# A hybrid decoder block on eight cores: the out-projection weight in sixteen pieces, and the pooling and query sums moved to the end of the second pair of chunks

## The chip, the cores and the metric

The kernel runs on the 8 cores of one Trainium2 chip. All cores run the same program. Each core owns 128 of the 1024 tokens and writes their output rows; the cores do not talk to one another. The metric is device time in microseconds (us) of the slowest core.

## The reference, cut to what matters

```python
hn = modulate(rms_norm(h, norm_mix_gain), sh_m, sc_m)          # adaLN: six vectors from c @ w_ada
u, qkv, z, b, a = split(hn @ w_in)                             # 256 + 3*768 + 768 + 6 + 6 columns
y_pool = rms_norm(einsum(trailing means of u (2/4/8/16) - u, w_pool)) * pool_scale
q, k, v = split(silu(causal_conv4(qkv)))                       # 6 heads of 128, q and k l2-normalised
y_gdn = rms_norm(gated_delta_rule(q, k, v, g(a), sigmoid(b)), o_gain) * silu(z)
h = h + gt_m * (concat(y_pool, y_gdn) @ w_out)                 # w_out: 1024 x 1024 float32
hn = modulate(rms_norm(h, norm_ffn_gain), sh_f, sc_f)
h = h + gt_f * ((silu(gate) * up) @ w_down)                    # gate, up = split(hn @ w_gate_up)
out = rms_norm(h, norm_final_gain)
```

The gated delta rule is a recurrence over the sequence. In chunks it needs, for each chunk and head, the product of the keys with themselves, weighted by decays, the inverse of a unit triangular matrix made of it, and a state of 128x128 that passes from chunk to chunk.

## The kernel before, in words

All data is float32. Every core computes the recurrence over a window of eight chunks of 128 tokens that ends with its own tokens; so the key and value projections and the recurrence are done for 1024 tokens, and queries, z, the pooling mixer, the out-projection and the FFN for the core's own 128. There is no scheduler: each engine has its own program written out in order, and semaphores (`s_...`) tie them. A wait holds all that stands behind it on its engine. SyncE (SP) issues nearly all loads, in one fixed order.

The program has three stages. First the norm, the modulation vectors and the projections (`window_project`, `small_project`, `z_project`), up to about 250 us. Then the recurrence, in four pairs of chunks: `first_pair()` for chunks 0 and 1, and one pass of the loop `for c0 in range(0, NCH, 2)` for each of (2, 3), (4, 5) and (6, 7). Last, from about 455 us, the own tokens' outputs, the out-projection (`out_project`, L2045), and the FFN.

A pair goes like this. TensorE makes the key products of both chunks (`kk`, into PSUM banks 0 to 3), transposes keys (`keys`), and multiplies keys by the state (`k_state`). VectorE's `key_products(cc)` copies an identity into `Uq`, multiplies the key products by the decay matrix `Em` into `NA`, copies four masked blocks of `NA` into `Uq` (`masked`, L1353, four COPY_PREDICATED), and transposes (L1377). Then come six levels of the block inverse, `lv` 1 to 6, for both chunks in turn: `level_x` on TensorE (L1882), a copy of its result by ScalarE (L952: `Xq`, at level 6 `Xh`), `level_y` on TensorE, and `level_t` on VectorE. Between the levels stand the state work of the pair before (`v_new`, `state_delta`, `k_state`) and preparations of the next pair: `decay_args` on TensorE (L1797), `decay_exp` on ScalarE (L870, into `Em`), and on GpSimd (POOL) `rk_tri` (L709), `decay` (L718, `Em` times `rkt`), `decay_weights` (L697). At level 5 ScalarE also copies the diagonal blocks (`diagonal`, L961 and L964).

`keep_clock(b, n)` issues n matmuls of 512 columns (L1594) whose result nobody reads.

The own sums (`own_sums`, L1841 and L1845) are twelve records of one column for the squares of the queries, and the pooling mixer's product with `w_pool`. They stand at the end of `first_pair` on TensorE, ahead of the second pair's `kk`. They need the late queries (`late_q` on ScalarE: Silu L854, Square L856). ScalarE then squares the pooling product (L989, `s_pss`), and VectorE's `own_sums_read` (L1310 to L1313), between `key_products(2)` and `key_products(3)`, copies the results out of PSUM bank 4 and signals `s_ssr`. TensorE waits for `s_ssr` ahead of `k_state(0)`, which writes bank 4. `own_gains` on VectorE (L1320 to L1330) uses the results at level 4 of the second pair.

The out-projection weight `wo` (4 MB) is loaded over the keys and values of chunks 0 to 5, by one DMA (L593), once these are dead. SP waits for `s_ks`, `s_kk` and `s_vtr` (L590 to L592). Behind it on SP stand the loads of the gate/up weight, `g_load` (L578), the first with a wait for the state of chunk 5.

## Time and profile before

| | us |
|---|---|
| runs: lowest, median, highest (3 runs) | 595.21, 597.61, 602.8 |
| the profiled execution: its time | 595.09 |
| its spans: slowest core (core 0), fastest core (core 4) | 593.5, 581.9 |
| TensorE busy on core 0 | 526.4 (89%) |
| VectorE, ScalarE, GpSimd busy on core 0 | 381.8, 217.7, 197.2 |
| chain that ended last: TensorE, DMA, VectorE, issue, ScalarE | 64%, 10%, 8%, 7%, 6% |

The profile is of one execution. The tables are of core 0, the slowest, unless a row says otherwise. The busy share of TensorE counts `keep_clock` too, so a busy TensorE may be one that only waits. An idle time with "issue" behind it is one in which the engine waited for nothing that the profile shows. The queue q8 in the DMA tables carries instructions.

### The profile page before, as it was taken

To read this page: it belongs to the slowest core of one execution; us is meant where nothing else is said; L and a number is where in the kernel's file an instruction comes from. 1 tells how busy PE (TensorE), PEld (TensorE's weight loads), DVE (VectorE), ACT (ScalarE), POOL (GpSimd) and SP (SyncE) were. 2 spreads that over 40 slices of the span, in tenths; PEclk is the share of its full clock that TensorE was granted. 3 is DMA by queue.
4 is the path that set the end of the run, shared out by engine and by line. 5 is a ranking of instruction groups with operands and counts; after the bars stand their busy time and mean duration, and the time that the engine had idled before them with its cause. 6 is when DMAs were issued, how large, how long until landed. Compare 5 with 4: busy or idle time off the path is not lost.

```text
span 593.5 us, 15073 instructions; the slowest of 8 cores (581.9 to 593.5 us)
## 1 busy us (share of the span) xinstructions
PE 526.4 (89%) x6095; PEld 411.3 (69%) x6095; DVE 381.8 (64%) x624; ACT 217.7 (37%) x311; POOL 197.2 (33%) x133
## 2 busy tenths in 40 slices
PE   0989999999898998988987899999879879999993
PEld 0558778888686887866765667767667637888882
DVE  2578438578966889692547546547424438988944
ACT  3354332323240332513250142151116218866822
POOL 8845614302441677651353052050002820000000
PEclk9999978999898999879988989999979999999998
DMA  8988324544555663013200000000075869999420
GB/s 223 305 288 264 117 72 137 147 142 146 155 196 167 205 208 130 2 56 103 76 2 1 5 4 2 5 3 2 4 285 181 308 211 269 348 340 385 158 107 36
DMA packets 18376, 85.98 MB, mean 145 GB/s; under 512 B 2116, under 2 KB 2820, under 8 KB 13060
## 3 DMA queue, kind: packets, MB, share of 16 engines
q1 hardware_dynamic: 17312, 83.43, 42.7%
q10 hardware_dynamic: 772, 1.51, 0.9%
q8 instruction: 49, 0.80, 0.6%
q0 software_dynamic: 224, 0.08, 0.3%
q14 instruction: 19, 0.16, 0.1%
HBM read 84.49 MB, written 0.52 MB: 143 GB/s over the span
## 4 chain that ended last, share of the span: by engine, by line
PE 64%; DMA 10%; DVE 8%; issue 7%; ACT 6%; POOL 3%; SPq 1%; DVEq 0%; ACTq 0%; POOLq 0%
PE ps L1690 11%; PE ps L1882 8%; PE ps L1804 7%; PE ps L1594 7%; PE ps L2085 6%; DMA w_raw<-w_in 5%; DMA ada_mw<-w_adam 5%; PE ps L2115 4%; PE ps L2090 3%; PE ps L1744 3%; PE ps L1656 2%; PE ps L2045 2%; PE ps L1852 2%; POOL w_lo L682 1%; ACT Um L964 1%
## 5 line engine op out<-in xcount | busy, mean ns | idle before, releaser
L682 POOL TENSOR_TENSOR w_lo<-w_raw,w_hi 128x1024 fp32r<-128x1024 f32 x26 | 67.8, 2618 | 119.3 <-ACT w_hi L821 119.3
L1594 PE MATMUL ps<-ones,tri 128*128 128x512 bf16 x212 | 62.7, 420 | 7.7 <-ACT Um L964 2.8
L821 ACT ACTIVATE w_hi<-w_raw 128x1024 fp32r<-128x1024 f32 x26 | 27.5, 1058 | 97.3 <-DMA w_raw<-w_in 97.3
L1690 PE MATMUL ps<-hn_hi,w_lo 128*128 128x512 f32 x160 | 54.8, 425 | 0.4 <-POOL w_lo L682 0.4
L952 ACT ACTIVATE Xq<-ps 128x192 f32<-128x192 f32 x40 | 13.2, 331 | 111.9 <-PE ps L1882 111.9
L1206 DVE SCALAR_TENSOR_TENSOR ada_acc<-ada_w,cols,ada_acc 128x1024 f32<-128x1024 f32 x28 | 49.2, 1756 | 5.2 <-DMA ada_w<-w_ada 2.4
L1690 PE MATMUL ps<-hn_lo,w_hi 128*128 128x512 f32 x160 | 51.6, 405 | 0.0
L1690 PE MATMUL ps<-hn_hi,w_hi 128*128 128x512 f32 x160 | 51.1, 401 | 0.0
L1137 DVE SCALAR_TENSOR_TENSOR acc<-ps,cols,acc 128x1023 f32<-128x1023 f32 (+2 forms) x36 | 46.1, 1279 | 3.6
L1535 DVE TENSOR_TENSOR g_lo<-g_raw,g_hi 128x2048 fp32r<-128x2048 f32 x20 | 44.9, 2286 | 3.9 <-ACT g_hi L926 3.9
L1594 PEld LDWEIGHTS ps<-ones,tri 128*128 128x128 bf16 x212 | 19.4, 107 | 27.5 <-issue 17.9
L926 ACT ACTIVATE g_hi<-g_raw 128x2048 fp32r<-128x2048 f32 x20 | 37.2, 1916 | 0.0
L1690 PEld LDWEIGHTS ps<-hn_lo,w_hi 128*128 128x128 f32 x160 | 31.4, 197 | 7.2
L1690 PEld LDWEIGHTS ps<-hn_hi,w_lo 128*128 128x128 f32 x160 | 30.6, 199 | 8.2 <-issue 3.0
L1690 PEld LDWEIGHTS ps<-hn_hi,w_hi 128*128 128x128 f32 x160 | 31.2, 195 | 7.1
L2085 PE MATMUL ps<-g_lo,h2n_hi 128*128 128x512 f32 x88 | 34.4, 391 | 1.9 <-ACT h2n_hi L1030 1.5
L697 POOL TENSOR_TENSOR slg_hi<-tri,gl_hi 128x768 fp32r<-128x768 f32 x8 | 11.8, 1469 | 71.4 <-PE ps L1797 71.4
L1882 PEld LDWEIGHTS ps<-Tq,NA 32*32 32x32 f32 x1728 | 20.9, 108 | 20.9 <-issue 20.6
L791 POOL TENSOR_TENSOR fstat<-fstat,mhalf 128x1 f32<-128x1 f32 x1 | 0.6, 551 | 103.6 <-DVE fstat L1504 103.6
L2085 PE MATMUL ps<-g_hi,h2n_hi 128*128 128x512 f32 x88 | 34.3, 389 | 0.0
L1882 PE MATMUL ps<-Xq,Uq 32*32 32x32 f32 x1632 | 25.1, 195 | 7.3 <-issue 7.3
L1882 PEld LDWEIGHTS ps<-Xq,Uq 32*32 32x32 f32 x1632 | 21.1, 107 | 12.9 <-issue 11.9
(275 smaller groups left out, 1183.5 us busy)
## 6 DMA issues: line engine op xcount, KB each, us to landing
g_raw<-w_gu SPq DMA_DIRECT2D x22, 1024.0 KB, 10.3
ada_w<-w_ada SPq DMA_DIRECT2D x32, 512.0 KB, 5.0
w_raw<-w_in SPq DMA_DIRECT2D x26, 512.0 KB, 5.3
d_raw<-w_down SPq DMA_DIRECT2D x11, 1024.0 KB, 8.6
ada_mw<-w_adam SPq DMA_DIRECT2D x8, 1024.0 KB, 13.8
hn_f<-x_t SPq DMA_DIRECT2D x8, 512.0 KB, 11.1
wo<-w_out SPq DMA_DIRECT2D x1, 4096.0 KB, 14.8
gate_m<-b_ada ACTq DMA_DIRECT2D x1, 512.0 KB, 5.4
```

The source lines that it names most:

```text
L682: g.tensor_tensor(w_lo[slot(t)][:, :, :], w_raw[slot(t)][:, :, :], w_hi[slot(t)][:, :, :].bitcast(F32), ALU.subtract).then_inc(s_wlo, 1)
L821: a.activation(w_hi[slot(t)][:, :, :], w_raw[slot(t)][:, :, :], ACT.Copy).then_inc(s_whi, 1)
L926: a.activation(g_hi[h % GH][:, :, :], g_raw[h % GS][:, :, :], ACT.Copy).then_inc(s_ghi, 1)
L1137: last = v.scalar_tensor_tensor(out=dst[:, back:SEQ], in0=src[:, 0:SEQ - back], scalar=conv_col(j, HEADS + n), in1=dst[:, back:SEQ], op0=A ...
L1206: v.scalar_tensor_tensor(out=ada_acc[:, :], in0=ada_w[q % AW][:, :], scalar=ccol, in1=ada_acc[:, :], op0=ALU.mult, op1=ALU.add).then_inc(s ...
L1535: v.tensor_tensor(g_lo[h % GS][:, :, :], g_raw[h % GS][:, :, :], g_hi[h % GH][:, :, :].bitcast(F32), ALU.subtract).then_inc(s_glo, 1)
L1594: t_.matmul(ps[:, b, :], tri[:, :].bitcast(BF16)[:, 0:P], ones[:, :].bitcast(BF16).unsqueeze(1).to_broadcast([P, 2, 2 * P]), start=True, s ...
L1690: last = t_.matmul(ps[:, bank + b, :], w[slot(t)][:, k, :], h[:, k, b * HALF:(b + 1) * HALF], start=(k == 0 and i == 0), stop=(k == KT - 1 ...
L1804: last = t_.matmul(ps[:, b, n * P:(n + 1) * P], lhs(h), rhs(h), start=True, stop=True)
L1882: return t_.matmul(ps[row:row + size, b, col:col + size], lhs, rhs, start=True, stop=True)
L2085: t_.matmul(ps[:, 2 + j % 3, :], h2n_hi[:, half * KH + n, :], w[:, n, :], start=(half == 0 and i == 0), stop=False)
L2115: last = t_.matmul(ps[:, 6 + b, :], h[j % 2][:, n, :], w[j % len(w)][:, n, b * HALF:(b + 1) * HALF], start=(j == 0 and n == 0 and i == 0), ...
```

## The change

It has two parts.

The load of `wo` is cut into sixteen pieces of 128x512 (256 KB), issued by SP one behind the landing of the other: each piece but the first waits for the count of all before it. Six may go when the first two chunks' keys and values are dead, six more after chunk 3, the last four after chunk 5, which is where the one load stood. The out-projection waits for all sixteen.

The own sums go from the end of the first pair to the end of the second on TensorE, VectorE and ScalarE, from bank 4 to bank 5, and the root on GpSimd from behind chunk 3 to behind chunk 5. `own_gains` goes to the third pair. The wait for `s_ssr` goes ahead of `keys(4)`. In the first pair `decay_args(3)` is issued at level 6, ahead of that level's `keep_clock` and products, and not after them; six `keep_clock` matmuls at the end of the pair go. On ScalarE `decay_exp(2)` comes behind the diagonal copies, `decay_exp(3)` behind level 6, and `late_q` last.

```diff
-            sy.wait_ge(s_ks, 2 * 6)
-            sy.wait_ge(s_kk, 2 * 6)
-            sy.wait_ge(s_vtr, 2 * 6)
-            sy.dma_start(wo[:, :, :], w_out.rearrange("(k p) n -> p k n", p=P)).then_inc(s_wo, 16)
+            for done, ks in ((2, range(0, 3)), (4, range(3, 6)), (6, range(6, KT))):
+                sy.wait_ge(s_ks, 2 * done)
+                sy.wait_ge(s_kk, 2 * done)
+                sy.wait_ge(s_vtr, 2 * done)
+                for k in ks:
+                    for b in range(2):
+                        if k or b:
+                            sy.wait_ge(s_wo, 16 * (2 * k + b))
+                        r = slice(b * HALF, (b + 1) * HALF)
+                        sy.dma_start(wo[:, k, r], w_out[k * P:(k + 1) * P, r]).then_inc(s_wo, 16)
...
-                if cc == 3:
+                if cc == 5:
                     pool.wait_ge(s_pms, 1)
...
                     if c0 == 0 and lv == LEVELS - 1:
+                        decay_exp(3)
                         late_q()
-                        decay_exp(2)
-                        decay_exp(3)
+                    if c0 == 2 and lv == LEVELS - 1:
                         act.wait_ge(s_pmm, 1)
                         a.activation(pooled[:, :, :].rearrange("p t n -> p (t n)"),
-                                     ps[:, 4, 0:POOL_W], ACT.Square,
+                                     ps[:, 5, 0:POOL_W], ACT.Square,
                                      accum_out=pstat[:, 0:1]).then_inc(s_pss, 1)
...
                     if lv == Q_LEVELS:
                         for cc in pair:
                             diagonal(cc)
+                        if c0 == 0:
+                            decay_exp(2)
...
                 key_products(c0)
-                if c0 == 2:
-                    own_sums_read()
                 key_products(c0 + 1)
...
+                if c0 == 2:
+                    own_sums_read()
...
-                    if lv == 5:
-                        decay_args(2)
+                    if lv in (5, 6):
+                        decay_args(lv - 3)
...
-                decay_args(3)
-                keep_clock(0, 6)
-                own_sums()
...
+                if c0 == 4:
+                    pe.wait_ge(s_ssr, 1)
                 keys(c0)
-                if c0 == 2:
-                    pe.wait_ge(s_ssr, 1)
                 k_state(c0 - 2)
...
+                if c0 == 2:
+                    pe.wait_ge(s_exp, 2 * 5 + 1)
+                    own_sums()
...
-            pe.wait_ge(s_wo, 16)
+            pe.wait_ge(s_wo, 16 * 2 * KT)
```

How the instructions stand on ScalarE from the last diagonal copy of the first pair to the first copy of the second, before (the number behind a name is its buffer):

```order
L964 ACTIVATE Um_165<-Uq_183 32x6x32 x4
L952 ACTIVATE Xh_188<-ps 64x384
L952 ACTIVATE Xh_189<-ps 64x384
L854 ACTIVATE qT<-qT 128x384
L856 ACTIVATE qsq<-qT 128x768
L870 ACTIVATE Em_176<-ps 128x384 x2
L870 ACTIVATE Em_177<-ps 128x384 x2
L989 ACTIVATE pooled,pstat<-ps 128x256
L952 ACTIVATE Xq_184<-ps 128x192
```

and with the change:

```order
L970 ACTIVATE Um_165<-Uq_183 32x6x32 x4
L876 ACTIVATE Em_176<-ps 128x384 x2
L958 ACTIVATE Xh_188<-ps 64x384
L958 ACTIVATE Xh_189<-ps 64x384
L876 ACTIVATE Em_177<-ps 128x384 x2
L860 ACTIVATE qT<-qT 128x384
L862 ACTIVATE qsq<-qT 128x768
L958 ACTIVATE Xq_184<-ps 128x192
```

The exponentials of chunk 2 (`Em_176`) now stand ahead of the level 6 copies, those of chunk 3 behind them, and the late queries' two activations behind both.

TensorE over the same place, before:

```order
L1882 MATMUL ps<-Th_187,NA_179 64x64 x6
L1594 MATMUL ps<-ones,tri 128x512 x4
L1882 MATMUL ps<-Um_164,Xh_188 64x64 x6
L1882 MATMUL ps<-Um_165,Xh_189 64x64 x6
L1797 MATMUL ps<-slg_hi,below_r 128x384
L1797 MATMUL ps<-slg_lo,below_r 128x384
L1797 MATMUL ps<-slg_hi,below_r 128x384
L1797 MATMUL ps<-slg_lo,below_r 128x384
L1594 MATMUL ps<-ones,tri 128x512 x6
L1841 MATMUL ps<-ones,qsq 128x1 x6
L1845 MATMUL ps<-wpb,pooled 128x128 x2
L1804 MATMUL ps<-kv 128x128 x12
```

and with the change:

```order
L1890 MATMUL ps<-Th_187,NA_179 64x64 x6
L1805 MATMUL ps<-slg_hi,below_r 128x384
L1805 MATMUL ps<-slg_lo,below_r 128x384
L1805 MATMUL ps<-slg_hi,below_r 128x384
L1805 MATMUL ps<-slg_lo,below_r 128x384
L1602 MATMUL ps<-ones,tri 128x512 x4
L1890 MATMUL ps<-Um_164,Xh_188 64x64 x6
L1890 MATMUL ps<-Um_165,Xh_189 64x64 x6
L1812 MATMUL ps<-kv 128x128 x12
```

The key products (`ps<-kv`) of the second pair now stand right behind the first pair's last products. The own sums stand in front of the third pair's key products, the end of the second pair, with nothing else moved there.

## Rows read from the trace of the kernel before

**Rows 1.** Span and mean granted TensorE clock of the slowest core.
```profile
core 0: 593.5 us, clock 0.952
```
**Rows 2.** Timeline, ScalarE: start, duration, instruction, idle before it and its releaser.
```profile
297.18 1.48 ACT L964 ACTIVATE Um<-Uq 32x192 f32<-32x192 f32 x4
...
301.00 0.49 ACT L952 ACTIVATE Xh<-ps 64x384 f32<-64x384 f32 x1 [1.11 <-PE ps L1882]
...
302.99 1.28 ACT L870 ACT_TABLE_LOAD   x1
304.28 0.87 ACT L870 ACTIVATE Em<-ps 128x384 f32<-128x384 f32 x2
...
325.20 0.33 ACT L952 ACTIVATE Xq<-ps 128x192 f32<-128x192 f32 x1 [1.83 <-PE ps L1882]
...
359.49 0.49 ACT L952 ACTIVATE Xh<-ps 64x384 f32<-64x384 f32 x1 [1.38 <-PE ps L1882]
...
370.26 0.33 ACT L952 ACTIVATE Xq<-ps 128x192 f32<-128x192 f32 x1 [1.90 <-PE ps L1882]
```
**Rows 3.** Timeline, TensorE, from the first pair's last products to the second pair.
```profile
301.80 1.61 PE L1882 MATMUL ps<-Um,Xh 64*64 64x64 f32 x24
...
308.44 1.40 PE L1841 MATMUL ps<-ones,qsq 128*128 128x1 f32 x12
309.70 0.69 PE L1845 MATMUL ps<-wpb,pooled 128*128 128x128 f32 x4
...
317.63 2.40 PE L1804 MATMUL ps<-Sm,kv 128*128 128x128 f32 x12 [3.91 <-DVE ssq L1313]
```
**Rows 4.** Timeline, VectorE, key products of chunks 2 and 3.
```profile
312.57 3.90 DVE L1353 COPY_PREDICATED Uq<-lmask,NA 32x192 f32<-32x192 int16 x4
...
317.30 0.24 DVE L1364 COPY Uq<-ident_q 128x192 f32<-128x192 f32 x1
...
318.91 1.57 DVE L1353 COPY_PREDICATED Uq<-lmask,NA 32x192 f32<-32x192 int16 x4
320.59 0.38 DVE L1377 STREAM_TRANSPOSE Tq<-Uq 128x192 f32<-128x192 f32 x1
```
**Rows 5.** Timeline, GpSimd, behind the first pair.
```profile
304.92 1.96 POOL L718 TENSOR_TENSOR Em<-Em,rkt 128x384 f32<-128x384 f32 x2 [7.12 <-ACT Em L870]
306.81 1.41 POOL L763 MEMSET Um<- 128x768 f32 x2
...
312.46 1.47 POOL L697 TENSOR_TENSOR slg_hi<-tri,gl_hi 128x768 fp32r<-128x768 f32 x1
```
**Rows 6.** Timeline, SP: the issue of the out-projection weight's load.
```profile
431.36 0.39 SPq L593 DMA_DIRECT2D wo<-w_out  x1
```
**Rows 7.** DMA issues: KB each, median us to landing; whole program.
```profile
wo<-w_out SPq DMA_DIRECT2D x1, 4096.0 KB, 14.8
...
out<-fin SPq DMA_DIRECT2D x1, 256.0 KB, 2.1
```
**Rows 8.** Tile wo: duration min/median/max in ns, first and last start.
```profile
L2045 PE MATMUL ps<-wo,yT x32: 592/592/667, 466.3 to 481.7; 128*128 128x512 f32 x32
```
**Rows 9.** Timeline, TensorE, behind the query products, inside the load: core 0.
```profile
440.42 0.91 PE L1882 MATMUL ps<-Xq,Uq 32*32 32x32 f32 x55 [1.75 <-issue]
```
**Rows 10.** The same place on core 6.
```profile
434.77 1.10 PE L1882 MATMUL ps<-Xq,Uq 32*32 32x32 f32 x55 [5.14 <-issue]
```
**Rows 11.** Timeline, ScalarE: copies of levels 4 and 5, pairs (4, 5) and (6, 7).
```profile
387.53 0.33 ACT L952 ACTIVATE Xq<-ps 128x192 f32<-128x192 f32 x1 [4.32 <-PE ps L1882]
...
393.86 0.33 ACT L952 ACTIVATE Xq<-ps 128x192 f32<-128x192 f32 x1 [0.45 <-PE ps L1882]
...
434.22 0.33 ACT L952 ACTIVATE Xq<-ps 128x192 f32<-128x192 f32 x1 [7.56 <-PE ps L1882]
...
445.43 0.33 ACT L952 ACTIVATE Xq<-ps 128x192 f32<-128x192 f32 x1 [0.66 <-PE ps L1882]
```
**Rows 12.** DMA queue of instructions, 367 to 411 us: packets, MB, share.
```profile
q8 instruction: 9, 0.15, 1.5%
```

More of the change, by code:

```diff
@@ L1311, in own_sums_read @@
                                 ALU.add).then_inc(s_pms, 1)
-                v.tensor_copy(y[:, 0:PT, :].rearrange("p k n -> p (k n)"), ps[:, 4, 0:POOL_W])
-                v.tensor_scalar(ssq[:, N48:], ps[:, 4, QN_C:QN_C + HEADS], EPS, None,
+                v.tensor_copy(y[:, 0:PT, :].rearrange("p k n -> p (k n)"), ps[:, 5, 0:POOL_W])
+                v.tensor_scalar(ssq[:, N48:], ps[:, 5, QN_C:QN_C + HEADS], EPS, None,
                                 ALU.add).then_inc(s_ssr, 1)
@@ L1463, in _ @@
                         query_products()
-                    if c0 == 2 and lv == 4:
+                    if c0 == 4 and lv == 4:
                         own_gains()
@@ L1840, in own_sums @@
                 for h in range(HEADS):
-                    last = t_.matmul(ps[:, 4, QN_C + h:QN_C + h + 1], qsq[:, h, :], ones[:, 0:1],
+                    last = t_.matmul(ps[:, 5, QN_C + h:QN_C + h + 1], qsq[:, h, :], ones[:, 0:1],
                                      start=True, stop=True)
@@ L1844, in own_sums @@
                 for t in range(PT):
-                    last = t_.matmul(ps[:, 4, t * P:(t + 1) * P], pooled[:, t, :], wpb[:, t, :],
+                    last = t_.matmul(ps[:, 5, t * P:(t + 1) * P], pooled[:, t, :], wpb[:, t, :],
                                      start=True, stop=True)
```

## The prediction

> **What bounds the kernel now.** I read the spans of the cores first: core 0 ends last [rows 1], and as all cores run one program, a stage that shrinks on all of them shrinks the result. Then the chain of waits from 300 to 325 us, and the timelines of that stretch engine by engine. Between the last level 6 copy of the first pair at 301.00 and the second level 1 copy of the second pair at 325.20 lie 24.2 us; between the same two copies one pair later, 359.49 and 370.26, lie 10.8 [rows 2]. So the first crossing costs 13.4 us more than a plain one, and that is the most that moving work out of it can give. The reader should see the order of its steps: ScalarE does the late queries first, then loads a table for 1.28 us and only then makes the exponentials of chunk 2, at 304.28 [rows 2]; TensorE makes the own sums ahead of the key products [rows 3]; GpSimd, idle for 7.12 us until those exponentials, starts at 304.92 [rows 5]; and `k_state(0)` waits 3.91 us for `own_sums_read` [rows 3].
>
> The second place is the load of `wo`: issued at 431.36 [rows 6], landed 14.8 us later [rows 7], first used at 466.3 [rows 8]. Nobody waits for it: 20.1 us pass between landing and use. But inside it TensorE stands still for 1.75 us on core 0 [rows 9] and for 5.14 us on core 6 at the same instruction [rows 10], with nothing shown as releaser. Level 4 to level 5 takes 11.21 us in this pair and 6.33 in the pair before it [rows 11]. Instructions come through a DMA queue too, nine packets in 44 us [rows 12]; I take the stall as a fetch of instructions that stands behind the 4 MB.
>
> **Term 1, the first crossing.** ScalarE is free at 298.66 (297.18 + 1.48). A table load of 1.28 and the two exponentials, 0.87, put `decay_exp(2)` at 299.95 to 300.8, its first half near 300.4 [rows 2]. The level 6 copies wait behind it; the second, at 301.00 before, ends near 301.9 instead of 301.5. `decay_args(3)` now stands ahead of the level 6 products, so I put the end of these at 304.4 against 303.4 (301.80 + 1.61 [rows 3]): a loss of 1.0 at this point.
>
> GpSimd then sets the pace. It starts at 300.4, not 304.92, and has no gap: `decay` of chunk 2, 1.96; three memsets of 0.7, 2.1; `rk_tri`, a product of the shape of L697, 1.47; `decay` of chunk 3, 1.96; two decay weights and the next `rk_tri`, 4.4 [rows 5]. That is 11.9, with two gaps of 0.2: busy until about 312.7. This matters to VectorE. The four masked copies of chunk 2 took 3.90 us, those of chunk 3 took 1.57 [rows 4], and the slow ones started at 312.57 beside GpSimd's two decay weights, which run from 312.46 for 3 us [rows 5]. The excess of 2.33 is two copies that each stood until the GpSimd operation in flight ended. With the change the identity copy of chunk 2 (from 305.1) and its four masked copies all fall into GpSimd's busy time, and each costs one of its operations. So they end with GpSimd, at about 313.0, and the transpose at 313.4. Before, it ended at about 316.9. Chunk 3 follows in the time from 317.30 to 320.97 (320.59 + 0.38 [rows 4]), 3.7 us: 317.1. TensorE's last two `keep_clock` matmuls and the level 1 product take some 1.2 us until the copy starts: 318.3 against 325.20, a gain of 6.9. TensorE's own path is shorter: key products, keys and `k_state` from 304.4 are over by 310. If the copies are held less, the end is set by TensorE and VectorE alone, some 4 us earlier: a gain of 11. I take 7.0, the nearer to the rows, with bounds 6 and 11.
>
> Here ScalarE alternates: exponentials, the late queries' Silu, exponentials again in the second pair. Two more table loads of 1.28 us than before [rows 2] follow. The first is in the sum. The two others fall where ScalarE waits for TensorE, and cost nothing; if their cover were gone they would cost 2.6. The Trainium skill, "ScalarE: Activation LUTs", section on table sets, asks to batch activations by set, and this change does the opposite; by that rule the sum would be 2.6 us worse.
>
> **Term 2, the second crossing.** The own sums land in front of the third pair's key products: 1.40 and 0.69, from 308.44 to the key products 1.8 us apart [rows 3]. VectorE reads them behind ScalarE's square, about as late. The chain grows by 2.0; bounds 1.5 and 3.5 (the whole busy time with ScalarE's square and VectorE's three reads behind it, none of it covered). The wait of `keys(4)` for `s_ssr` stands behind twelve key products and is over by then. `own_gains` in the third pair stands where VectorE idles, as it did in the second: 0. GpSimd's wait for the mean square comes when it is otherwise idle: 0; uncovered, it would delay `rk_tri(6)` by some 3 us, which is needed a pair later.
>
> **Term 3, the load.** The excess of levels 4 to 5 is 4.88 (11.21 − 6.33 [rows 11]). Part of it is twelve query products in place of four decay arguments; twelve products of that kind took at most 2.40 [rows 3]. So the load costs core 0 between 2.5 and 4.9 there; on core 6, whose stall is 3.4 longer [rows 9, 10], up to 8.3. I take 4.5.
>
> **Term 4, what the pieces cost.** A piece lies between 0.93 us (14.8 / 16) and some 2.7; 256 KB out took 2.1 [rows 7]. I take 2.3: six in 14 us and four in 9. A pair of chunks takes some 45 us (325.20 to 370.26 [rows 2]), so the first two groups may start about 90 and 45 us ahead of the third, and that one at 431.4 as before; the last piece lands near 441, before 446, and 25 us ahead of its use [rows 8]. SP is held meanwhile, but its next load, the first `g_load`, waits for the state of chunk 5, which comes two levels later. So the load stays hidden: 0. Sixteen pieces are in flight for 37 us, and at nine packets in 44 us [rows 12] seven or eight fetches of instructions meet one. Behind 256 KB, and not 4 MB, a fetch waits under 0.9 us, and most fetches run ahead of need: 0.5 in all, bounds 0 and 4. The trace moved these 4 MB at 14.8 us in one piece, and sixteen serial ones take 37. The Trainium skill, "DMA: Bandwidth & Descriptors", Bandwidth, asks for DMAs of 1 MiB and more, and gives about 2.0 us fixed for each; by it the change makes the load slower. The row of the first use says that this is not paid for.
>
> **Sum.** −7.0 + 2.0 − 4.5 + 0.5 = −9.0. The profiled execution took 595.09 (its span is 593.5), so 586.1. It was at the low end of the three runs, 2.5 under their median of 597.61; I put the new median 0.9 above the profiled sum: **587.0**. A measurement of this kernel can tell about 2% from no change, here 12 us: below 585.7 or above 609.6.
>
> **Rivals.**
> - *Both gains at their upper ends.* GpSimd does not hold VectorE's copies as often, and the slow cores lose 7 us to the load: −11 + 2 − 7 + 0 = −16, or 580. For it: core 6's stall, and the fact that the slowest of eight cores is one with bad luck in its stalls. Against it: GpSimd has work without a gap for 12 us. Chance 0.26.
> - *The load is not the cause of the stall.* The stall belongs to the instructions at this place, as shorter ones elsewhere do. Then only the crossing remains, −7.0 + 2.0: 591. Against it: at the same instruction the stall has two sizes on two cores, and the load is what both have beside it. Chance 0.13.
> - *Pieces hold up the fetches as the whole load did.* One mechanism, in the recurrence from 343 us on: each of seven fetches that meet a piece stalls TensorE by what lies between 1.75 and 5.14 [rows 9, 10], say 3.2. Then +22.4 in place of +0.5 and no gain from the load: −7.0 + 2.0 + 22.4 = +17.4, or 613. It ends slower than before from 0.7 us for each fetch on (5.0 / 7, with the load's gain gone too). Against it: one piece is a sixteenth of the queue. Chance 0.05.
> - *The extra table loads and the busy GpSimd eat the crossing's gain.* Term 1 is 3, term 3 stands: −3 + 2 − 4.5 + 0.5 = −5, or 591. Chance 0.06.
>
> The forecast has the remaining 0.50, and a range of its own from 583 to 591. **Numbers.** Range 579 to 595: it takes in the upper and the two smaller cases, and leaves out the slower one and the tails. Faster by over 2%: the first rival and a third of the forecast, 0.42. Slower by over 2%: 0.03. Within: 0.55.
>
> **What would show it.** In the profile after, ScalarE's table load stands directly behind the diagonal copies, and GpSimd's `decay` starts near 300.5. VectorE's four masked copies of chunk 2 take over 4 us. The gap from the last `Xh` copy to the second `Xq` copy is about 17 us at the first crossing (24.2 before) and about 12.8 at the second (10.8 before). TensorE's stalls without a releaser behind the query products shrink to about 1 us on every core, and levels 4 to 5 of the last pair take about 7. The last piece lands before 445. I am wrong on the sum if GpSimd's order does not hold VectorE (a gap near 13), if the last pair keeps its 11 us, or if stalls over 2 us appear in the second and third pair, beside the pieces.

## The result, and the profile after

The changed kernel took 592.23 us in the median of 20 runs (586.43 to 608.48), the kernel before 597.97 in as many. The ratio is 0.9911, 95% interval [0.9885, 0.9936]: about 5.3 us faster, well clear of noise, and inside 2%. I had forecast 587.0, about 11 us below the kernel before. The range of 579 to 595 holds the result, and the direction was right, but half the gain is missing. Medians here are of all runs, but ratios and their intervals leave out the slow ones, in which mostly the cores of one die show a lower granted clock: 12 of the 20 runs of the changed kernel count, seven of 14 in experiment 12 and only two of six in experiment 10, and the profiled executions of 10 and 12 were slow ones. The profiled execution took 591.04 us, with a span of 589.5 on core 3, its slowest, and 586.8 on core 0. The rows here are of core 0 where nothing else is said, so that they answer to those of before.

The first crossing, ScalarE (start, duration, instruction, idle before it and its releaser), for [rows 2]:

```profile
298.92 1.28 ACT L876 ACT_TABLE_LOAD   x1
300.21 0.87 ACT L876 ACTIVATE Em<-ps 128x384 f32<-128x384 f32 x2
301.11 0.86 ACT L958 ACTIVATE Xh<-ps 64x384 f32<-64x384 f32 x2
...
302.89 1.28 ACT L860 ACT_TABLE_LOAD   x1
...
319.13 0.33 ACT L958 ACTIVATE Xq<-ps 128x192 f32<-128x192 f32 x1 [3.51 <-PE ps L1890]
```

Two copies now stand in one row, so the last `Xh` starts near 301.5, and the second `Xq` follows 17.6 us later, not 24.2. GpSimd and VectorE in the same stretch, for [rows 4, 5]:

```profile
300.84 2.01 POOL L724 TENSOR_TENSOR Em<-Em,rkt 128x384 f32<-128x384 f32 x2 [2.79 <-ACT Em L876]
...
308.45 1.58 POOL L703 TENSOR_TENSOR slg_hi<-tri,gl_hi 128x768 fp32r<-128x768 f32 x1
310.00 1.58 POOL L703 TENSOR_TENSOR slg_lo<-tri,gl_lo 128x768 fp32r<-128x768 f32 x1
311.54 1.58 POOL L715 TENSOR_TENSOR rkt<-tri,nfk 128x768 f32<-128x768 f32 x1
```
```profile
307.81 5.54 DVE L1361 COPY_PREDICATED Uq<-lmask,NA 32x192 f32<-32x192 int16 x4
313.45 0.38 DVE L1385 STREAM_TRANSPOSE Tq<-Uq 128x192 f32<-128x192 f32 x1
...
315.34 1.50 DVE L1361 COPY_PREDICATED Uq<-lmask,NA 32x192 f32<-32x192 int16 x4
```

GpSimd is busy from 300.84 to 313.12, and the four masked copies of chunk 2 end just behind it: 5.54 us for what takes chunk 3 1.50 us at 315.34, when GpSimd is idle. The transpose at 313.45 was forecast for 313.4.

The second crossing, TensorE, core 0 and then core 6:

```profile
353.73 1.50 PE L1849 MATMUL ps<-ones,qsq 128*128 128x1 f32 x12
355.09 0.69 PE L1853 MATMUL ps<-wpb,pooled 128*128 128x128 f32 x4
355.62 4.47 PE L1812 MATMUL ps<-kv 128*128 128x128 f32 x24
```
```profile
352.07 1.50 PE L1849 MATMUL ps<-ones,qsq 128*128 128x1 f32 x12
353.44 0.69 PE L1853 MATMUL ps<-wpb,pooled 128*128 128x128 f32 x4
353.96 2.84 PE L1812 MATMUL ps<-kv 128*128 128x128 f32 x24
```

The same 24 key products take 4.47 us on one core and 2.84 on the other. The view by windows names the reason: in the two stretches below, the key products of core 0 and of core 6, the granted clock (the number behind POOL's) is 0.61 and 1.00. In the 3 us just ahead it was 1.00 on both cores, so core 0 has gone from 2.4 to 1.2 GHz right behind the own sums, for part of the stretch.

```profile
355.60:360.00 4.40, 4.40 (x27) 4.40 (x26) 2.81 (x9) 0.59 (x2) 1.99 (x2) 0.61 0.00 0
```
```profile
353.90:356.80 2.90, 2.90 (x29) 2.90 (x28) 1.63 (x6) 0.59 (x2) 1.57 (x2) 1.00 0.00 0
```

The load: the page's row of it [rows 7], SP's row [rows 6], and levels 4 and 5 of the last pair on ScalarE [rows 11]:

```profile
wo<-w_out SPq DMA_DIRECT2D x16, 256.0 KB, 2.8
```
```profile
335.03 107.68 SPq L599 DMA_DIRECT2D wo<-w_out  x16
444.36 11.76 SPq L578 DMA_DIRECT2D g_raw<-w_gu  x6
```
```profile
431.45 0.33 ACT L958 ACTIVATE Xq<-ps 128x192 f32<-128x192 f32 x1 [4.32 <-PE ps L1890]
...
438.65 0.33 ACT L958 ACTIVATE Xq<-ps 128x192 f32<-128x192 f32 x1 [0.45 <-PE ps L1890]
```

Levels 4 to 5 take 7.20 us on core 0, not 11.21. The long stalls of TensorE without a releaser are now in the second and third pair:

```profile
327.52 0.26 PE L1890 MATMUL ps<-Xq,Uq 32*32 32x32 f32 x6 [1.07 <-issue]
...
340.02 0.87 PE L1890 MATMUL ps<-Xq,Uq 32*32 32x32 f32 x58 [1.67 <-issue]
...
375.56 0.31 PE L1890 MATMUL ps<-Xq,Uq 32*32 32x32 f32 x10 [1.72 <-issue]
...
389.22 0.89 PE L1890 MATMUL ps<-Xq,Uq 32*32 32x32 f32 x63 [1.25 <-issue]
```

Only the second and the fourth lie beside pieces of the load, which on this core are in flight for about 15 us from 335.0 and as long from 384.7; the other two lie beside none. Over the eight cores, the kernel before has 12 stalls of more than 1 us in these two pairs. The changed kernel has 26, of which 14 lie beside a piece.

**The account.** One core says little where stalls differ by core, so the table has the mean over the eight cores of the profiled execution. Its kernels below the first two are those of the experiments that follow. The table is read off ScalarE's copies as above: "crossing" from the last `Xh` of a pair to the second `Xq` of the next; a pair's "levels" from its second `Xq` of level 1 to its last `Xh`; the recurrence is their sum, with the third crossing (10.8 in every kernel). The last column is the number of cores on which the 24 key products of chunks 4 and 5 take over 3.5 us.

| kernel | 1st pair | 1st cross. | 2nd pair | 2nd cross. | 3rd pair | 4th pair | recurrence | key products slow |
|---|---|---|---|---|---|---|---|---|
| before | 34.0 | 23.7 | 32.7 | 10.8 | 32.8 | 38.7 | 183.5 | 0 of 8 |
| after | 34.7 | 17.5 | 33.6 | 14.0 | 34.0 | 32.6 | 177.3 | 5 |
| pieces only | 33.6 | 24.0 | 32.9 | 10.8 | 34.3 | 32.8 | 179.1 | 0 |
| sums only | 34.9 | 17.7 | 33.1 | 13.5 | 33.1 | 37.9 | 180.9 | 2 |
| after, table loads moved | 34.2 | 17.5 | 33.1 | 13.5 | 34.1 | 32.3 | 175.6 | 2 |
| after, GpSimd held | 34.6 | 13.7 | 33.0 | 13.8 | 34.2 | 33.1 | 173.3 | 3 |
| after, sums for keep_clock | 34.9 | 17.7 | 35.4 | 13.5 | 34.2 | 32.7 | 179.0 | 8 |
| the three together | 35.0 | 13.8 | 35.1 | 13.3 | 33.2 | 32.9 | 174.0 | 8 |
| after, pieces not serial | 34.6 | 17.9 | 35.8 | 13.8 | 36.4 | 34.7 | 184.1 | 5 |
| after, keep_clock ahead | 34.8 | 17.7 | 34.5 | 14.2 | 33.3 | 32.9 | 178.2 | 1 |
| after, sums in level 6 | 34.2 | 17.6 | 34.2 | 13.1 | 33.3 | 33.1 | 176.2 | 7 |
| GpSimd held, loads moved | 34.3 | 13.7 | 34.0 | 13.6 | 34.1 | 32.4 | 173.0 | 2 |
| the same, sums in level 6 | 34.2 | 13.7 | 34.9 | 12.6 | 34.5 | 32.5 | 173.3 | 6 |
| after, 32 pieces | 34.4 | 17.4 | 33.1 | 13.5 | 33.1 | 32.9 | 175.3 | 2 |

The recurrence shrank by 6.2 us. What stands ahead of it differed by up to 4 us from one profiled execution to the next, with the same code, so the ratios of many runs and these segments have to be read together.

### The profile page after: what moved, and what is told of

Its sections match the earlier page's. It is cut to its first block, busy times and chain, and to the rows that moved or that the text cites. A ratio compares the mean times of both kernels' runs of the same rounds, so it can differ in the third digit from the quotient of the medians.

```text
span 589.5 us, 15100 instructions; the slowest of 8 cores (574.8 to 589.5 us)
## 1 busy us (share of the span) xinstructions
PE 525.6 (89%) x6089; PEld 409.2 (69%) x6089; DVE 379.9 (64%) x624; ACT 220.4 (37%) x313; POOL 197.6 (34%) x133
## 4 chain that ended last, share of the span: by engine, by line
PE 60%; DVE 11%; issue 8%; POOL 7%; DMA 7%; ACT 5%; DVEq 0%; SPq 0%; POOLq 0%; ACTq 0%
PE ps L1890 9%; PE ps L1698 7%; PE ps L1812 7%; PE ps L1602 6%; PE ps L2093 6%; DMA w_raw<-w_in 6%; PE ps L2123 5%; PE ps L2098 3%; PE ps L1752 3%; PE ps L1664 2%; DVE ada_acc L1214 2%; POOL w_lo L688 2%; PE ps L1860 2%; PE ps L2053 2%; ACT Um L970 1%
## 5 line engine op out<-in xcount | busy, mean ns | idle before, releaser
L1214 DVE SCALAR_TENSOR_TENSOR ada_acc<-ada_w,cols,ada_acc 128x1024 f32<-128x1024 f32 x28 | 45.8, 1634 | 5.5 <-DMA ada_w<-w_ada 2.8
L2093 PE MATMUL ps<-g_lo,h2n_hi 128*128 128x512 f32 x88 | 34.4, 391 | 1.8 <-ACT h2n_hi L1038 1.5
L703 POOL TENSOR_TENSOR slg_hi<-tri,gl_hi 128x768 fp32r<-128x768 f32 x8 | 11.8, 1472 | 70.9 <-PE ps L1805 70.9
L2093 PE MATMUL ps<-g_hi,h2n_hi 128*128 128x512 f32 x88 | 34.3, 389 | 0.0
L1361 DVE COPY_PREDICATED Tq<-lmask,ps 128x192 f32<-128x192 int16 x32 | 11.4, 358 | 33.2 <-PE ps L1890 33.2
## 6 DMA issues: line engine op xcount, KB each, us to landing
hn_f<-x_t SPq DMA_DIRECT2D x8, 512.0 KB, 10.8
```

Source lines behind the costliest of these rows:

```text
L1214: v.scalar_tensor_tensor(out=ada_acc[:, :], in0=ada_w[q % AW][:, :], scalar=ccol, in1=ada_acc[:, :], op0=ALU.mult, op1=ALU.add).then_inc(s ...
L2093: t_.matmul(ps[:, 2 + j % 3, :], h2n_hi[:, half * KH + n, :], w[:, n, :], start=(half == 0 and i == 0), stop=False)
```

## The experiments

Each ratio is to the kernel before on the same chip. The chips differ (the kernel before has medians of 604.0, 596.5 and 604.7 us on the three that were used), so medians on different chips aren't compared.

**1 and 2. Each half of the change alone.** First the kernel before with the sixteen pieces:

```diff
-            sy.dma_start(wo[:, :, :], w_out.rearrange("(k p) n -> p k n", p=P)).then_inc(s_wo, 16)
+            # three groups of pieces, as in the change
```

> The kernel before with only the sixteen serial pieces of wo; own sums, exponentials and all else as before. Theory (the big load holds up TensorE's instruction fetches; small serial pieces do so less, but not never): the last pair's levels 4 to 5 fall from about 11.8 us (mean of cores, second copies) to about 6.8 and levels 5 to 6 by 0.9, while levels of the second and third pair that run beside pieces grow by 0.5 to 1.5 each; in sum 3 to 5 us faster than before, ratio about 0.993. Rival 1 (the stall belongs to the instructions at that place): the last pair keeps its 11 us, ratio 1.000. Rival 2 (the pieces cost as much as they give): last pair at 6.8, but the pairs before grow by 5, ratio 1.000.

600.15 against 603.99 us, ratio 0.9937 [0.9909, 0.9966]. Then the changed kernel with one load:

```diff
-            for done, ks in ((2, range(0, 3)), (4, range(3, 6)), (6, range(6, KT))):
+            sy.wait_ge(s_ks, 2 * 6)  # and s_kk, s_vtr; then the one dma_start of wo
```

> The changed kernel with wo in one load again. Theory: the first crossing stays at about 17.5 us (last Xh copy to second Xq copy, 23.7 before), the second at 14.0 (10.8 before), the last pair has its 11 to 12 us of levels 4 to 5 again; 1 to 2.5 us faster than before, ratio about 0.997. In the second pair levels 4 to 5 stay at about 7 us (5.6 before) if the extra table load on ScalarE is what lengthens them, and fall back to 5.6 if the pieces of wo did it. In the third pair levels 4 to 5 fall from 7.5 to 6.3 if the pieces did it. Rival (the two parts hinder each other): this alone gives the whole 5 us, ratio 0.991.

602.15 us, 0.9975 [0.9948, 1.0002]; this interval just takes in no change at all. The recurrence falls by 4.4 us with the pieces and by 2.6 with the sums moved; 7.0 together, 6.2 in the changed kernel, and the two ratios multiplied give 0.991. So the halves do not lean on each other, and the smaller is the one that I had put at −5.0 (−7.0 + 2.0). Levels 4 to 5 of the third pair came back to 6.4 us (6.3 forecast), so there the pieces lengthen them. In the second pair they came to 6.6, between the 7 and the 5.6 by which I had wanted to tell the table load from the pieces, and that left both. With one load the stall is back in the last pair, here TensorE of that kernel on core 0:

```profile
427.54 0.84 PE L1884 MATMUL ps<-Xq,Uq 32*32 32x32 f32 x49 [2.68 <-issue]
428.35 2.86 PE L1806 MATMUL ps<-Rm,Um 128*128 128x128 f32 x12
```

The stall is dearer than its own length. The twelve products behind it take 2.86 us at a granted clock of 0.51 (428.35 to 431.20), where the same twelve a pair earlier take 1.58 at 1.00.

**3. The exponential table loaded early.** A one-column exponential behind the late queries, so that no table load falls between the levels of the second pair:

```diff
                         late_q()
+                        a.activation(sso[:, 0:1], mhalf[:, 0:1], ACT.Exp)
```

> The changed kernel with one more ScalarE instruction, an exponential of one column behind the late queries' square, which takes the table load of the second pair's exponentials into ScalarE's idle time of 9.6 us. Theory (table load on the path): levels 4 to 5 of the second pair fall from 7.3 to about 6.0, the kernel is 1.3 us faster than the changed one, ratio to before about 0.989. Rival (the pieces of wo lengthen that stretch): nothing moves there, ratio 0.991 as the changed kernel.

597.25 us, 0.9885 [0.9855, 0.9915]. The level that held the load shrank from 7.3 to 6.9 us in the mean. The load had been worth 0.4 at most, which is within what stalls move a level from one execution to the next. The rest of what makes this level longer than in the kernel before (5.6) looks like a stall that stood one level earlier there: that level fell from 7.0 to 5.7. No run shows this by itself.

**4. GpSimd held back.** The decay weights of chunk 4 wait until both T tiles of the second pair are out of VectorE:

```diff
                 if cc % 2 and cc + 1 < NCH:
+                    if cc == 3:
+                        pool.wait_ge(s_t, q_level(3, 0))
                     decay_weights(cc + 1)
```

> The changed kernel with GpSimd's decay weights for chunk 4 (and with them the next triangle product) held until VectorE has transposed chunk 3's first blocks. Theory (VectorE's copies from SBUF to SBUF stand until the GpSimd operation in flight ends): the four masked copies of chunk 2 fall from 5.5 to about 2.1 us, the first crossing from 17.5 to about 14 us, the kernel is 3 us faster than the changed one, ratio to before about 0.986. Rival (the masked copies wait for something else, or TensorE sets the crossing): copies or crossing keep their length, ratio 0.991.

593.13 us, 0.9822 [0.9795, 0.985], where experiment 3 has 0.9885 on the same chip. VectorE and GpSimd of that kernel, core 0:

```profile
306.56 2.04 DVE L1363 COPY_PREDICATED Uq<-lmask,NA 32x192 f32<-32x192 int16 x4
308.70 0.38 DVE L1387 STREAM_TRANSPOSE Tq<-Uq 128x192 f32<-128x192 f32 x1
```
```profile
305.28 1.96 POOL L724 TENSOR_TENSOR Em<-Em,rkt 128x384 f32<-128x384 f32 x2 [0.20 <-POOL rkt L715]
312.78 1.47 POOL L703 TENSOR_TENSOR slg_hi<-tri,gl_hi 128x768 fp32r<-128x768 f32 x1 [5.54 <-DVE Tq L1387]
```

With nothing else changed, the masked copies went from 5.54 to 2.04 us and the crossing from 17.5 to 13.7. That GpSimd's work holds VectorE's copies is thereby shown, not argued. The other chip of the changed kernel matters little here: its ratio, 0.9911 [0.9885, 0.9936], lies clear of this one's interval.

**5, 6 and 8. Where the own sums stand.** The sums in the place of the `keep_clock` matmuls at level 6 of chunks 2 and 3:

```diff
-                keep_clock(b, {LEVELS - 2: 2, LEVELS - 1: 3}.get(lv, 2))
+                if cc in (2, 3) and lv == LEVELS - 1:
+                    own_sums(cc - 2)
+                else:
+                    keep_clock(b, {LEVELS - 2: 2, LEVELS - 1: 3}.get(lv, 2))
```

> The changed kernel with the own sums in the second pair not behind its level 6 products but ahead of its two level 6 products of the first kind, in the place of two times three keep_clock matmuls: the pooling product ahead of chunk 2's, the query sums ahead of chunk 3's. Theory (the own sums cost the second crossing because they stand on TensorE's path in front of the key products, 1.8 us, and because TensorE runs at half clock through the key products behind them on some cores): the second crossing falls from 14.0 us to about 11.3 (10.8 before the change), the key products take 2.9 us on all cores, 2.7 us faster than the changed kernel, ratio to before about 0.987. Rival (VectorE's reads behind ScalarE's square set the crossing): it stays above 13, ratio 0.991.

596.28 against 596.47, 1.0000 [0.9956, 1.0044]. This theory fell. The crossing shrank by 0.6 us only, level 6 grew by 1.2, and the key products ran slow on all eight cores (4.16 to 5.49 us). The table has this kernel's recurrence 4.5 us under that of the kernel before, and the times show nothing of it; why is open. Edits 3, 4 and 5 in one kernel:

> The changed kernel with the three edits together: GpSimd's decay weights for chunk 4 held until chunk 3's blocks are transposed, the early exponential, and the own sums at level 6. Theory (the three places are separate stretches of one path): first crossing about 13.7 us, second about 11.3, sum of the gains 4.3 + 2.7 + 0.4 us, ratio to before about 0.977. Rival (what is gained in one crossing is given back by stalls further on): ratio above 0.982, that of the kernel with GpSimd's wait alone.

586.81 us, 0.986 [0.9802, 0.9918]; the recurrence of 174.0 is no better than with GpSimd held alone. Then four `keep_clock` matmuls directly ahead of the sums, which otherwise stand as in the change (one run):

```diff
+                    keep_clock(0, 4)
                     own_sums()
```

> The changed kernel with four keep_clock matmuls ahead of the own sums at the end of the second pair. Theory (TensorE's granted clock falls on some cores because the key products stand behind little work and one-column products): the key products of chunks 4 and 5 take about 2.9 us on all cores, where in the changed kernel they took 4.5 to 5.0 on four of eight; the second crossing is about as long as before, since four matmuls cost 0.9 us. Rival (the fall has nothing to do with what stands ahead): some cores still need over 4 us. The time of the whole is not what this run is for.

590.12 us; a single run gives no ratio. The key products take 2.84 us on seven cores and 4.12 on one, so the rival, by which some cores stay slow, isn't quite gone. The crossing is 14.2 all the same: the four matmuls cost what the clock gave back.

```profile
348.03 1.04 PE L1602 MATMUL ps<-ones,tri 128*128 128x512 bf16 x4
348.90 1.40 PE L1849 MATMUL ps<-ones,qsq 128*128 128x1 f32 x12
```

**7. The pieces without the waits between them.** Each group of six, six and four is issued at once, at the same three times:

```diff
-                        if k or b:
-                            sy.wait_ge(s_wo, 16 * (2 * k + b))
```

> The changed kernel without the waits of the sixteen pieces for one another: the three groups (1.5, 1.5 and 1 MB) are each issued at once. Theory (a fetch of instructions stands behind what is outstanding): stalls grow with the group. The last pair's levels 4 to 5, with 1 MB outstanding at most 4 us, come to 7 to 9 us (6.8 with serial pieces, 11.8 with the one load), and in the second and third pair levels 3 to 5 grow by 1 to 3 us against the changed kernel; ratio to before 0.993 to 0.997. Rival (that the load was moved ahead did it, and the waits between the pieces do nothing): no stretch moves by more than 0.5 us, ratio 0.991.

597.0 against 596.47, 1.003 [0.9994, 1.0067]: the whole gain is gone. Levels 4 to 5 of the second, third and fourth pair take 9.5, 9.7 and 8.9 us in the mean, against 7.3, 7.5 and 6.8 with the waits. TensorE of this kernel, core 0:

```profile
339.54 0.87 PE L1888 MATMUL ps<-Xq,Uq 32*32 32x32 f32 x58 [3.03 <-issue]
...
435.13 0.84 PE L1888 MATMUL ps<-Xq,Uq 32*32 32x32 f32 x49 [1.86 <-issue]
```

Same bytes, same sizes, same starting points: how much is outstanding at once sets the stall.

That it is the fetch of instructions which waits can be read from the instruction queue. On core 6 of the kernel before, the stall lasts from 429.63 to 434.77 us [rows 10]. The queues from 429.6 to 432.0, and from 432.0 to 434.8:

```profile
q1 hardware_dynamic: 209, 0.86, 100.9%
```
```profile
q1 hardware_dynamic: 190, 0.78, 94.5%
q8 instruction: 1, 0.02, 2.9%
```

The load has the path to itself, then one packet of 16 KB comes on the instruction queue (at 432.07, for 1.30 us), and 1.4 us behind it TensorE goes on. In five kernels (before, the change, experiments 1, 2 and 7) all 158 stalls of more than 1 us without a releaser, from 325 to 447 us on all cores, end 1.1 to 1.7 us behind such a packet. With serial pieces (59 stalls) the packet had always begun before TensorE stood still. With more outstanding, 22 of 99 packets began only inside the stall, up to 2.4 us late.

**9 and 11. The sums in level 6, with its keep_clock matmuls kept.**

```diff
                 keep_clock(b, {LEVELS - 2: 2, LEVELS - 1: 3}.get(lv, 2))
+                if cc in (2, 3) and lv == LEVELS - 1:
+                    own_sums(cc - 2)
```

> The changed kernel with the own sums in level 6 of the second pair, behind the one-column matmuls of chunks 2 and 3, which stay. Theory (second crossing is long by two parts: the sums' own 2.5 us on TensorE ahead of the key products, and key products at half clock behind them on some cores): both go, the crossing's mean falls from 14.0 us in the changed kernel to 10.8 to 11.5, the 24 key-product records take 2.8 to 3.1 us on all eight cores, level 6 of the second pair grows by 0 to 1 us; sum about 2 us faster than the changed kernel, ratio to the kernel before 0.985 to 0.991. Rival (the low clock comes from the sums themselves, wherever they stand): records over 4 us on most cores, crossing at 13 us or more, ratio 0.990 to 1.000.

595.27 against 604.68, 0.9871 [0.9823, 0.9919]. The ratio is where the theory put it, and the mechanism isn't: the crossing is 13.1, and the key products are slow on seven cores, at a granted clock of 0.54 on core 0. The rival was right on both, though not on the ratio. On core 2 alone the key products ran at full clock (2.94 us), and there the crossing was 11.1, as the theory had it.

```profile
352.40 5.10 PE L1812 MATMUL ps<-kv 128*128 128x128 f32 x24
```

The same with edits 3 and 4:

> The run before with the own sums in level 6 as well, the one-column matmuls kept. Theory: the three gains add up, first crossing 13.7 us, second 10.8 to 11.5, ratio 0.976 to 0.982. Rival (what is saved at the second crossing comes back in level 6 of the second pair or as a stall of instruction fetch in the third pair): 0.981 to 0.986, as without it.

0.9844 [0.9786, 0.9903]. It adds nothing to experiment 10: what the crossing saves (13.6 to 12.6) comes back in the levels of the second pair (34.0 to 34.9), as the rival said. On the two cores with key products at full clock the crossing is again 11.1.

**10. The table load and GpSimd's wait together.** Edits 3 and 4 on the changed kernel.

> The changed kernel with GpSimd's decay weights of chunk 4 held back until the second pair's first masked copies are through, and with the one-column exponential behind the late query work; the own sums stay where the change puts them. Theory: first crossing 13.7 us (mean), where the changed kernel has 17.5, second crossing 13.5 to 14.0, recurrence 3.5 to 4.5 us shorter than the changed kernel; ratio to the kernel before 0.980 to 0.985. Rival (the gain of the held-back weights is given back once measured on this chip): 0.988 to 0.992.

593.67 against 604.68, 0.9742 [0.9661, 0.9822]. The ratio rests on two runs; that of the medians of all is 0.982, as in experiment 4. The recurrence, 173.0 us, is that of experiment 4 (173.3) too, so I take the two for equal.

**12. Thirty-two pieces of 128 KB.**

```diff
-                    for b in range(2):
+                    for b in range(4):
```

> The changed kernel with 32 pieces of 128 KB in place of 16 of 256 KB, each still waiting for the one ahead of it. Theory (a piece under way holds up the fetch of instructions for about the time it takes): the issue stalls of TensorE in levels 4 to 5 of the third pair shrink, the mean of that level from 7.5 us to 6.3 to 7.0, the recurrence 0.5 to 1.5 us shorter; ratio 0.988 to 0.992. Rival (the stall is a price of each piece that meets a fetch, whatever its size): the level stays at 7.5 us or grows, ratio 0.991 to 0.995.

600.24 against 604.68, 0.9891 [0.9847, 0.9935]. In the profile the theory holds: levels 4 to 5 of the third pair fall from 7.5 to 7.0 and no longer differ much by core (6.7 to 7.1, where the change has 6.7 to 8.9). As a time it can't be told from the change.

```profile
wo<-w_out SPq DMA_DIRECT2D x32, 128.0 KB, 2.3
```

## Why the prediction missed, step by step

No single step halved the gain. The second crossing had a wrong mechanism, three terms had a wrong size, and the step from the sum to the median added a gain that nothing backed.

- **What bounds the kernel: right.** Both places where the change acts were named, and they gave 6.2 and 6.1 us.
- **Term 1, −7.0, measured −5.6.** The crossing gave 6.2; the first pair's levels took 0.7 back. The steps of the mechanism were right: masked copies over 4 us (5.54), a gap of about 17 (17.6; mean 17.5). That the transpose fits to 0.05 us (313.45 for 313.4) is chance, since ScalarE was free 0.2 us later than in the kernel before. What the sum lacked is the clock: TensorE waits 3.41 us for that transpose, and from 315.38 to 317.30, just after it has gone on, its granted clock is 0.50.

```profile
313.98 0.59 PE L1602 MATMUL ps<-ones,tri 128*128 128x512 bf16 x2 [3.41 <-DVE Tq L1385]
```
```profile
315.38:317.30 1.92, 1.92 (x5) 0.55 (x5) 1.78 (x6) 0.24 (x1) 0.00 (x0) 0.50 0.03 9
```

  From the end of chunk 3's transpose (317.32) to the copy at 319.13 it takes 1.8 us, for which I had 1.2; in experiment 4, where the longest such wait is 0.85 us, it takes 1.4. In the levels, level 6 gives 0.3 of the 0.7 (7.0 us before, 7.3 on most cores after), which the forecast end of the copies had in it. The rest is no more than the spread: kernels with the same first pair have 34.2 to 35.0 us there.
- **The table loads, 0, measured at most 0.4.** The cover was there for most. The Trainium skill, "ScalarE: Activation LUTs", section on table sets, asks to batch by set. Experiment 3 keeps the three loads and only takes one off the path; the level that held it got 0.4 us shorter, not the 2.6 of two uncovered loads.
- **Term 2, +2.0, measured +3.3.** This is the step whose mechanism failed. I wrote that VectorE reads the sums "about as late", and took only TensorE's time for them; the upper bound of 3.5 had the reads uncovered. On core 6, at full clock, VectorE shows otherwise:

```profile
352.25 0.55 DVE L1403 COPY Um<-ps 64x384 f32<-64x384 f32 x1 [0.54 <-PE ps L1890]
354.93 0.15 DVE L1318 TENSOR_SCALAR pstat<-pstat 128x1 f32<-128x1 f32 x1 [2.12 <-ACT pooled L995]
355.00 0.42 DVE L1320 COPY y<-ps 128x256 f32<-128x256 f32 x1
355.33 0.15 DVE L1321 TENSOR_SCALAR ssq<-ps 128x6 f32<-128x6 f32 x1
355.40 0.25 DVE L1372 COPY Uq<-ident_q 128x192 f32<-128x192 f32 x1
355.89 1.02 DVE L1378 TENSOR_TENSOR NA<-ps,Em 128x384 f32<-128x384 f32 x2 [0.24 <-DVE Uq L1372]
```

  The same core in the kernel before:

```profile
355.50 0.55 DVE L1395 COPY Um<-ps 64x384 f32<-64x384 f32 x1 [0.54 <-PE ps L1882]
355.98 0.24 DVE L1364 COPY Uq<-ident_q 128x192 f32<-128x192 f32 x1
356.46 1.20 DVE L1370 TENSOR_TENSOR NA<-ps,Em 128x384 f32<-128x384 f32 x2 [0.24 <-PE ps L1804]
```

  With the change VectorE waits 2.12 us for ScalarE's square, and its three reads stand ahead of the key products. From the `Um` copy to the product with `Em` it takes 3.64 us, and 0.96 before. That is the crossing's 13.3 against 10.8: 2.5, where the sums alone are 1.9. On core 2 of experiment 9, where the sums come earlier and the clock stays, the reads wait for nothing and the crossing is 11.1. The rest, 0.7 in the mean, is the clock: five cores make the key products at 1.2 GHz in part, and core 3, the slowest core, has a crossing of 15.8. Nothing in my sum had this.
- **Term 3, −4.5, measured −6.1.** Mechanism right, the size too small. The stall was the load's: experiment 1 gives 5.9 in the last pair with nothing but the pieces, experiment 2 gives 0.8 without them. I had sized it mainly from core 0 [rows 11], whose 11.2 us for levels 4 to 5 was among the shorter: the mean over the cores was 11.8, and core 6 had 13.8. The stalls of the last pair fell by 4.2 us in the mean (6.8 to 2.7); at least part of the rest is the low clock behind them, which experiment 2 shows.
- **Term 4, +0.5, measured +2.2** in the second and third pair's levels. Of it 0.7 is there without pieces (experiment 2: 33.1 and 33.1, against 32.7 and 32.8 before), so the pieces cost 1.5 to 1.7, which is inside the bounds of 0 and 4. A piece takes 2.8 us, not 2.3. The pieces made more stalls rather than very long ones: 14 of over 1 us lie beside a piece, the longest 1.67. That is the failed part of this term; I had let most fetches run ahead of need. The sign that I had named, stalls over 2 us beside the pieces, did not show. That the load stays hidden was right: the sixteenth piece was issued by 442.7 and landed at 444.9 on core 0 (446.1 on core 3), and `wo` is first used at 459.5. The Trainium skill, "DMA: Bandwidth & Descriptors", Bandwidth, asks for DMAs of 1 MiB and more for three quarters of the peak rate, on measurements of loads issued by GpSimd. As throughput that holds for these loads of SP too (14.8 us in one piece, about 45 in sixteen). The kernel is faster with the small ones, since nobody waits for these bytes and the fetches of instructions wait behind them.
- **The sum.** −9.0 became −6.2 in the segments. The terms were off by +1.4, +1.3, −1.6 and +1.7: each miss is small, three of four go the same way.
- **From the sum to the median: a wrong step of its own.** I put the median 0.9 above the profiled sum, though that profiled execution stood 2.5 under the median of its kernel. The like-for-like reading was 597.6 − 9.0 = 588.6. With this 1.6 us of unbacked gain and the 2.8 of the terms, most of the distance of 5.2 between 587.0 and 592.2 is accounted for; the last 0.8 is within the spread of the stages ahead, and isn't traced further.
- **Rivals.** "Pieces hold up the fetches as the whole load did" was the right mechanism, kept small only by the waits: experiment 7 is that rival, at +6.8 us of recurrence against the change, not the +22 that I gave it. "The load is not the cause" is refuted by experiments 1 and 2. "Both gains at their upper ends" came near for the load (6.1 of 7) and not for the crossing; experiment 4 shows its condition met, 13.7 us once GpSimd holds the copies less. "The extra table loads and the busy GpSimd eat the crossing's gain" had the crossing give 3, and it gave 6.2. That the measured 592.2 lies close to the 591 of two of these rivals is chance, since neither mechanism took place.

**Open.** Why the clock falls behind the sums isn't settled. With `keep_clock` matmuls in one block directly ahead of the sums, the key products behind them ran slow on 2 of 24 cores (kernel before, experiments 1 and 8); without, on 21 of 56 (the change and experiments 2, 3, 4, 7, 10 and 12); with the sums spread in level 6, on 29 of 32, whether that level's own `keep_clock` matmuls were there or not. The counts show that the place matters. They don't show what in it decides, and in the kernel before and experiment 1 the sums stand a pair earlier, so place and pair change together there. Nor is it known why the times of experiment 5 stay where they were.

## What to carry to other kernels

Before a chain is shortened, ask what the engine that used to come late will now run beside: here GpSimd's early start cost VectorE 3.5 us, and a wait of one line that held it back shortened the recurrence by 4.0 us, nearly as much as the better half of the change. A large load that nobody waits for can still cost time, here by holding up the fetch of instructions. Cutting it up paid only with each piece waiting for the one ahead. And when work is moved, follow its readers too: the sums took 1.9 us of TensorE, but their square and reads stood in front of the next pair on two other engines.

## What the runs showed of the hardware that I had not expected

- Sixteen pieces with and without the waits between them, 256 KB each: TensorE's stalls without a releaser went from 1.67 to 3.03 us at one instruction of core 0, and levels 4 to 5 of three pairs grew by 2.1 to 2.2 us each.
- In the recurrence every stall of TensorE over 1 us without a releaser ended 1.1 to 1.7 us behind a 16 KB packet of the instruction queue (158 stalls in five kernels).
- Behind a stall of 2.68 us the granted clock was 0.51 for the next 2.85 us, and after a wait of 3.41 us that ended at 313.98 it was 0.50 from 315.38 to 317.30.
- Halving a piece shortened its landing only from 2.8 to 2.3 us.
- Four copies with a mask on VectorE took 1.50, 2.04 or 5.54 us, by what GpSimd did beside them, with the same tiles and shapes.
- The granted clock fell to 0.61 and 0.54 in stretches in which TensorE was busy all the time, behind twelve records of one column, on some cores and not on others that ran the same program.
